# Order of value units and linears on TensorE in the sample-attention stage of a hybrid decoder step

## The chip, the cores and the metric

One NeuronCore of a Trainium2 chip runs the whole kernel. The metric is the device time of one execution in microseconds; lower is better.

## The reference, cut to what matters

Two layers are computed for a prompt of 512 tokens and for 8 sample tokens with the same weights. The sample tokens attend to a paged cache of 4,096 positions each; the change lies where their probabilities are multiplied with the cached values, and where branch B's projection (`w_pb`) and the gates (columns of `w_in`) are computed.

```python
def mla_sample_attn(q_nope, q_rope, ckv_new, kr_new, ckv_past, kr_past, w_uk, w_uv):
    ...
    pr = jax.nn.softmax(sc, axis=-1).astype(ckv_past.dtype)
    o_lat = (jnp.einsum('bhts,bsr->bthr', pr[..., :npast], ckv_past)
             + jnp.einsum('bhts,bsr->bthr', pr[..., npast:], ckv_new))
    o = jnp.einsum('bthr,rhd->bthd', o_lat, w_uv)
    ...

def merge_and_ffn(x, h_a, h_b, h_c, gate, p):
    gates = jax.nn.sigmoid(gate.astype(jnp.float32)).astype(x.dtype).reshape(b, t, N_BRANCH, D_MODEL)
    mix = (gates[:, :, 0] * (h_a @ p['w_pa'])
           + gates[:, :, 1] * (h_b @ p['w_pb'])
           + gates[:, :, 2] * (h_c @ p['w_pc']))
    ...
```

## The kernel before

All 520 tokens lie along the free axis in two halves of 260, and a linear takes a weight slab of 128 output columns through TensorE in three passes (high by high, low by high, high by low parts); ScalarE and VectorE split each slab that a DMA brought. A value unit is 128 rows by 4 pages of 256 values: four DMAs of 128 KB load it into a slot of a ring (11 slots for the first 33 units, 9 for the other 31), and eight TensorE instructions read it. `values(col)` takes two units, and a layer has 64. SyncE's queue loads the even units and GpSimd's queue the odd ones, each once the unit that held the slot was read. In the stage that the change touches, TensorE goes eight times through the same turn: four units, the linear P1c (4 slices of weights, 256 KB), four units, the linear g1(c+1) (8 slices, 512 KB). Only the last turn differs: there the seventh and eighth unit come behind the gate linear.

Of the kernel before, what the change touches and what calls it, by code (L numbers as in the profile page):

```python
# [140 lines left out]
def nk_of(name):  # L141

    if name[:2] in ("uv", "uk"):
        return 2
    if name[:2] == "dn":
        return min(8, KF - 8 * int(name[3]))
    return {"q": 3, "P": 4}.get(name[0], 8)
# [33 lines left out]
class Signals:  # L181
# [16 lines left out]
    def mark(self, key, event=None, by=1):  # L198

        sem = self.sem(key)  # L200
        self.count[key] += by
        self.last = (key, self.count[key])
        if event is not None:
            layer = -1 if event.split()[0] in ("raw", "whi", "wlo") else self.layer
            assert (layer, event) not in self.at, event
            self.at[layer, event] = self.last
        return sem, by
# [4 lines left out]
    def upto(self, event, layer=None):  # L212

        if not self.known:
            return self.sem("pages_loaded"), 16
        layer = self.layer if layer is None else layer
        key, value = self.known[layer, event] if (layer, event) in self.known else self.known[-1, event]
        return self.sem(key), value
# [187 lines left out]
def trunk(nc, a, known):  # L406

    groups, slabs, narrow = plan()
    first_bank, before, ahead = places(groups, narrow)
    si = {n: i for i, (n, _) in enumerate(slabs)}  # L410
    NS = len(slabs)
    stack = ExitStack()
    with stack:
# [5 lines left out]
        def sb(name, shape, dt=F32):  # L419
            size = int(np.prod(shape[1:])) * mybir.dt.size(dt)  # L420
            t = nc.alloc_sbuf_tensor_at(name, shape, dt, offset=cursor[0])
            cursor[0] += (size + 31) // 32 * 32
            top[0] = max(top[0], cursor[0])
            return t
# [4 lines left out]
        hh, hl = sb("hh", [128, KD, T], F32R), sb("hl", [128, KD, T], F32R)  # L429
# [190 lines left out]
        def bank(g, b=0):  # L620
            return PS[:, first_bank[g] + b, :]
# [15 lines left out]
        def slab(name, hi):  # L637

            nk = nk_of(name)
            i, n = S.layer * NS + si[name], slab_columns(name)  # L640
            return (wh[i % W_RING][:, 0:n] if hi else wl[i % RAW_RING][:, 0:n]).rearrange("p (k m) -> p k m", k=nk)
# [1252 lines left out]
        def _(pe):  # L1894
# [4 lines left out]
            def begin(g):  # L1899

                assert groups[done_groups[0]] == g, (g, groups[done_groups[0]])
                for held in before[g]:
                    pe.wait_ge(*upto(last_read(held)))
                if S.layer:
                    for held in ahead[g]:
                        pe.wait_ge(*upto(last_read(held), S.layer - 1))
                done_groups[0] += 1

            def passes(out, w, x, k, first, last):

                pe.matmul(out, w[0], x[0], start=first, stop=False)  # L1911
                pe.matmul(out, w[1], x[0], start=False, stop=False)  # L1912
                return pe.matmul(out, w[0], x[1], start=False, stop=last)  # L1913

            def linear(g, parts, xh, xl, c0=0, full=T, ready=None, within={}):

                begin(g)  # L1920
                total = sum(nk_of(n) for n in parts)
                k0 = 0
                for n in parts:
                    pe.wait_ge(*upto(f"wlo {S.layer * NS + si[n]}"))
                    for k in range(nk_of(n)):
                        if ready:
                            pe.wait_ge(*upto(f"{ready}{k0}", S.layer - (ready == "lo h")))
                        w = [slab(n, True)[:, k, c0:c0 + 128], slab(n, False)[:, k, c0:c0 + 128]]
                        if full == T:
                            for b in range(2):  # L1930
                                c = slice(HT * b, HT * b + HT)
                                ins = passes(bank(g, b)[:, 0:HT], w, [xh[:, k0, c], xl[:, k0, c]], k0, k0 == 0, k0 == total - 1)
                        else:
                            ins = passes(bank(g)[:, 0:full], w, [xh[:, k0, 0:full], xl[:, k0, 0:full]], k0, k0 == 0, k0 == total - 1)
                        if k0 in within:
                            within[k0]()
                        k0 += 1
                    if n != parts[-1]:
                        ins.then_inc(*mark("slab_read", f"read {n}"))
                ins.then_inc(*mark("group_ready", f"pe {g}"))  # L1940
# [36 lines left out]
            for l in range(DEPTH):  # L1977
# [28 lines left out]
                for i, g in enumerate(("v01", "v23")):  # L2006
# [5 lines left out]
                    for b in range(2):  # L2012
                        c = slice(128 * (2 * i + b), 128 * (2 * i + b) + 128)
# [164 lines left out]
                def turn_scores(c):  # L2178

                    begin(f"pt{c}n")  # L2180
                    pe.wait_ge(*upto(f"exps {c}"))
                    for q in range(4):
                        ins = turn(bank(f"pt{c}n")[:, 128 * q:128 * q + 128], scs[:, 512 * c + 128 * q:512 * c + 128 * q + 128])
                    ins.then_inc(*mark("group_ready", f"pe pt{c}n"))

                def values(col):

                    c = col // 4
                    pe.wait_ge(*upto(f"free pt{c}n"))
                    for g in range(2):  # L2190
                        u = 2 * col + g
                        pe.wait_ge(*upto(f"values {u}"))
                        for bj in range(4):
                            r = slice(32 * bj, 32 * bj + 32)
                            ins = pe.matmul(bank("O")[r, 256 * g:256 * g + 256], pT[c % 2][:, col % 4, r],  # L2195
                                            vpg[VALUE_SLOT[u]][:, bj, :], start=False, stop=u == 63)
                        if u < 63:
                            ins.then_inc(*mark("values_read", f"read V{u}"))
                    if col == 31:
                        ins.then_inc(*mark("group_ready", "pe O"))  # L2200
# [28 lines left out]
                for n, name in enumerate(KEY_FILLERS):  # L2229
                    begin(name)  # L2230
                    pe.wait_ge(*upto(f"wlo {l * NS + si[name]}"))
                    for k in range(8):
                        for b in range(2):
                            c = slice(HT * b, HT * b + HT)
# [22 lines left out]
                for k in range(8):  # L2257
# [5 lines left out]
                    for b in range(2):  # L2263
                        c = slice(HT * b, HT * b + HT)
# [9 lines left out]
                for c in range(8):  # L2274
                    if c < 7:
                        turn_scores(c + 1)
                    values(4 * c)
                    values(4 * c + 1)
                    if c == 2:
                        begin("bb")  # L2280
                        pe.wait_ge(*upto("lf"))
                        for p in range(2):
                            for n in range(4):
                                ins = pe.matmul(bank("bb", p)[:, 128 * n:128 * n + 128], ztok[:, n, 128 * p:128 * p + 128], tri[:, :], start=True, stop=True)
                        ins.then_inc(*mark("group_ready", "pe bb"))
                    pe.wait_ge(*upto("lo hb3"))
                    linear(f"P1{c}", [f"P1{c}"], brh[1], brl[1])
                    values(4 * c + 2)
                    if c < 7:
                        values(4 * c + 3)  # L2290
                        linear(f"g1{c + 1}", [f"g1{c + 1}"], hh, hl)
                    else:
                        linear("g00", ["g00"], hh, hl)
                        values(4 * c + 3)

                def gate(j, m, within={}):
                    linear(f"g{j}{m}", [f"g{j}{m}"], hh, hl, within=within)
# [167 lines left out]
            for b in range(2):  # L2465
                c = slice(HT * b, HT * b + HT)
# [222 lines left out]
```

## Time and profile before

| | |
|---|---|
| Time, median of 3 runs | 2049.99 us (2043.17 to 2050.4) |
| Time of the profiled execution | 2047.62 us |
| Its span | 2045.9 us |
| TensorE busy | 2019.8 us (99%) |
| VectorE / ScalarE / GpSimd busy | 1046.3 / 716.5 / 279.1 us |
| Share of TensorE in the chain that ended last | 94% |
| Moved by DMA | 322.44 MB, mean 158 GB/s |

The span is the time between the first and the last instruction in the profile. A share of busy time is a mean over the whole span; the stage that the change touches runs from about 319 to 425 us in the first layer and from about 1328 to 1435 us in the second. "Matmul ends are modelled" in the profile, so spacings are read from the starts.

### The profile page before, as it was taken

The numbers are of one execution on the slowest core, as the hardware profiler recorded it, in microseconds if no ns is written. First come the engines' busy times: TensorE is split into PE (matmuls) and PEld (weight loads), VectorE is DVE, ScalarE is ACT, GpSimd is POOL, SyncE is SP. The second block draws the span as 40 slices with busy tenths as digits, with TensorE's granted clock in tenths as the row PEclk, the third lists the DMA queues.
The fourth block names the chain that finished last, engine by engine and source line by source line (L and its number), as shares of the span: only waits on it lengthen the run. The fifth ranks groups of instructions, "written<-read, shape, count | busy, mean of one in ns | idle before, by whom it ended". The sixth has DMA issues, their size and how long they took to land.

```text
span 2045.9 us, 49885 instructions
## 1 busy us (share of the span) xinstructions
PE 2019.8 (99%) x21040; PEld 1917.4 (94%) x21040; DVE 1046.3 (51%) x1605; ACT 716.5 (35%) x1127; POOL 279.1 (14%) x520
## 2 busy tenths in 40 slices
PE   8999999999999999999999999999999999999998
PEld 8998888889999999999999988888899999999998
DVE  6776423366656444433367754234675654444324
ACT  4454114265333222222235531323653332222221
POOL 0003455600000000000000044555000000000000
PEclk9999999999999999999999999999999999999999
DMA  6417999942432333333353299999224333232332
GB/s 219 136 56 244 301 355 337 348 159 66 131 107 85 94 91 94 93 88 94 97 174 108 86 304 301 335 344 354 83 66 135 104 92 95 85 95 91 96 88 76
DMA packets 165557, 322.44 MB, mean 158 GB/s; under 512 B 24419, under 2 KB 104854, under 8 KB 164822
## 3 DMA queue, kind: packets, MB, share of 16 engines
q10 hardware_dynamic: 46944, 147.87, 23.4%
q1 hardware_dynamic: 93814, 100.04, 14.9%
q0 software_dynamic: 24576, 71.34, 10.0%
q8 instruction: 166, 2.72, 0.5%
q14 instruction: 57, 0.47, 0.1%
HBM read 307.08 MB, written 12.08 MB: 156 GB/s over the span
## 4 chain that ended last, share of the span: by engine, by line
PE 94%; DVE 2%; DMA 2%; ACT 1%; issue 1%; SPq 0%; ACTq 0%; DVEq 0%
PE PS L1911 28%; PE PS L1913 27%; PE PS L1912 27%; PE PS L2165 3%; PE PS L2195 3%; PE PS L1964 2%; PE PS L2170 1%; DMA raw<-in_wpack 1%; DMA vpg<-in_cache_vals 1%; PE PS L2221 0%; PE PS L2363 0%; PE PS L1950 0%; PE PS L1971 0%; DMA xT<-in_x_t 0%; DVE kxl L704 0%
## 5 line engine op out<-in xcount | busy, mean ns | idle before, releaser
L1911 PE MATMUL PS<-hh,wh 128*128 128x260 f32 x3008 | 863.2, 287 | 6.6 <-DVE wl L697 5.3
L1913 PE MATMUL PS<-hl,wh 128*128 128x260 f32 x3008 | 851.1, 283 | 0.0
L1912 PE MATMUL PS<-hh,wl 128*128 128x260 f32 x3008 | 850.1, 283 | 0.0
L1911 PEld LDWEIGHTS PS<-hh,wh 128*128 128x128 f32 x3008 | 567.9, 189 | 21.1 <-issue 6.9
L1913 PEld LDWEIGHTS PS<-hl,wh 128*128 128x128 f32 x3008 | 568.1, 189 | 0.0
L1912 PEld LDWEIGHTS PS<-hh,wl 128*128 128x128 f32 x3008 | 567.7, 189 | 0.2
L697 DVE TENSOR_TENSOR wl<-raw,wh 128x1024 fp32r<-128x1024 f32 (+4 forms) x326 | 351.0, 1078 | 314.8 <-ACT wh L1448 313.8
L1448 ACT ACTIVATE wh<-raw 128x1024 fp32r<-128x1024 f32 (+4 forms) x326 | 304.2, 937 | 490.2 <-PE PS L1913 476.4
L1911 PE MATMUL PS<-fh,wh 128*128 128x260 f32 x704 | 199.3, 283 | 0.0
L1913 PE MATMUL PS<-fl,wh 128*128 128x260 f32 x704 | 198.7, 282 | 0.0
L1912 PE MATMUL PS<-fh,wl 128*128 128x260 f32 x704 | 198.6, 282 | 0.0
L2639 POOL DMA_DIRECT2D vpg<-in_cache_vals x256 | 137.4, 537 | 87.3 <-PE PS L2195 56.8
L1912 PEld LDWEIGHTS PS<-fh,wl 128*128 128x128 f32 x704 | 132.6, 188 | 0.1
L1913 PEld LDWEIGHTS PS<-fl,wh 128*128 128x128 f32 x704 | 132.6, 188 | 0.0
L1911 PEld LDWEIGHTS PS<-fh,wh 128*128 128x128 f32 x704 | 132.5, 188 | 0.1
L1644 ACT ACTIVATE gsig<-gsig 128x520 f32<-128x520 f32 x48 | 30.6, 638 | 223.6 <-DVE gsig L1088 223.5
L1381 DVE TENSOR_TENSOR fsig<-PS,rs 128x520 f32<-128x520 f32 x44 | 30.8, 699 | 135.6 <-PE PS L1913 135.3
L2611 POOL DMA_DIRECT2D kx_most<-in_cache_keys x14 | 7.6, 546 | 660.8 <-issue 660.0
L1869 ACT ACTIVATE fsig<-fsig 128x520 f32<-128x520 f32 x44 | 28.2, 640 | 196.2 <-DVE fsig L1381 196.2
L2630 POOL DMA_DIRECT2D kpg<-in_cache_keys x112 | 60.1, 537 | 268.0 <-issue 214.4
L1088 DVE TENSOR_TENSOR gsig<-PS,rs 128x520 f32<-128x520 f32 x48 | 33.6, 699 | 123.1 <-PE PS L1913 122.3
L1913 PE MATMUL PS<-ml,wh 128*128 128x260 f32 x256 | 72.3, 283 | 0.0
(362 smaller groups left out, 2991.3 us busy)
## 6 DMA issues: line engine op xcount, KB each, us to landing
raw<-in_wpack ACTq DMA_DIRECT2D x238, 512.0 KB, 3.6
vpg<-in_cache_vals SPq DMA_DIRECT2D x256, 128.0 KB, 6.0
vpg<-in_cache_vals POOLq DMA_DIRECT2D x256, 128.0 KB, 5.4
kpg<-in_cache_keys SPq DMA_DIRECT2D x224, 144.0 KB, 4.5
kpg<-in_cache_keys POOLq DMA_DIRECT2D x112, 144.0 KB, 4.7
ky<-in_cache_keys POOLq DMA_DIRECT2D x96, 144.0 KB, 4.1
raw<-in_wpack ACTq DMA_DIRECT2D x48, 256.0 KB, 3.0
raw<-in_wpack ACTq DMA_DIRECT2D x16, 384.0 KB, 3.2
```

Source lines behind the costliest of these rows:

```text
L697: dve.tensor_tensor(wl[s][:, 0:n], raw[s][:, 0:n], wh[k % W_RING][:, 0:n].bitcast(F32), ALU.subtract).then_inc(*mark("w_low_ready", f"wlo ...
L1088: dve.tensor_tensor(halves(gsig[m % 2][:, :]), pair(f"g{j}{m}"), halves(rs[:, :]), ALU.mult).then_inc(*mark("gate_scaled", f"gate {j}{m}"))
L1381: dve.tensor_tensor(halves(fsig[f % 2][:, :]), pair(f"gt{f}"), halves(rs[:, :]), ALU.mult).then_inc(*mark("gate_scaled", f"scaled {f}"))
L1448: act.activation(wh[k % W_RING][:, 0:n], raw[k % RAW_RING][:, 0:n], ACT.Copy).then_inc(*mark("w_high_ready", f"whi {k}"))
L1911: pe.matmul(out, w[0], x[0], start=first, stop=False)
L1912: pe.matmul(out, w[1], x[0], start=False, stop=False)
L1913: return pe.matmul(out, w[0], x[1], start=False, stop=last)
L1964: return pe.transpose(out, in_, ident[0:n, 0:n])
L2165: ins = pe.matmul(out[32 * bj:32 * bj + 32, q, :], qlz[:, kk, 120 * g + 32 * bj:120 * g + 32 * bj + 32], pages[:, :, PAGE * kk:PAGE * kk + ...
L2195: ins = pe.matmul(bank("O")[r, 256 * g:256 * g + 256], pT[c % 2][:, col % 4, r], vpg[VALUE_SLOT[u]][:, bj, :], start=False, stop=u == 63)
L2630: pool.dma_start(key_page(w, bj, q), a["cache_keys"][bass.ds(l, 1), bass.ds(numbers[4 * q + bj], 1), :, :].rearrange("a n p c -> p (a n c) ...
L2639: pool.dma_start(vpg[VALUE_SLOT[u]][:, bj, :], a["cache_vals"][bass.ds(l, 1), bass.ds(numbers[4 * q + bj], 1), :, :].rearrange("a n p r -> ...
```

## The change

TensorE's order alone is changed; the loads, the slots and the programs of the other engines stay as they are. From the second turn on, all eight units of a turn are read in one go, and P1c and g1(c+1) (g00 in the last turn) follow back to back. The first turn stays as it was: four units, P10, four units, g11.

```diff
                 for c in range(8):
                     if c < 7:
                         turn_scores(c + 1)
-                    values(4 * c)
-                    values(4 * c + 1)
+                    for col in range(2 if c == 0 else 4):
+                        values(4 * c + col)
                     if c == 2:
                         begin("bb")
                         pe.wait_ge(*upto("lf"))
...
                     pe.wait_ge(*upto("lo hb3"))
                     linear(f"P1{c}", [f"P1{c}"], brh[1], brl[1])
-                    values(4 * c + 2)
-                    if c < 7:
-                        values(4 * c + 3)
-                        linear(f"g1{c + 1}", [f"g1{c + 1}"], hh, hl)
-                    else:
-                        linear("g00", ["g00"], hh, hl)
-                        values(4 * c + 3)
+                    if c == 0:
+                        values(2)
+                        values(3)
+                    name = f"g1{c + 1}" if c < 7 else "g00"
+                    linear(name, [name], hh, hl)
```

## Rows read from the trace of the kernel before

**Rows 1.** Timeline of TensorE around one burst: start, length in us, instruction.

```profile
323.59 0.28 PE L1913 MATMUL PS<-hbl,wh 128*128 128x260 f32 x1
323.80 1.93 PE L2195 MATMUL PS<-vpg,pT 128*32 128x256 f32 x32
325.66 0.39 PE L1911 MATMUL PS<-hh,wh 128*128 128x260 f32 x1
325.89 0.28 PE L1912 MATMUL PS<-hh,wl 128*128 128x260 f32 x1
326.01 0.28 PE L1913 MATMUL PS<-hl,wh 128*128 128x260 f32 x1
```

**Rows 2.** Stretch of one turn: busy us by engine, clock, DMA share, GB/s.

```profile
386.00:399.00 13.00, 13.00 (x140) 10.84 (x140) 5.92 (x11) 2.21 (x3) 8.59 (x16) 1.00 1.06 369
```

**Rows 3.** The tile of the value pages: waits of its instructions, and landing times.

```profile
  DMA vpg<-in_cache_vals: 1.1, 1
DMA to landing us min/median/max: 2.0/5.5/11.7
```

## The prediction

> TensorE bounds the kernel where the change acts: it is busy for all 13.00 us of a turn at full clock, while the DMA engines are full too, at a share of 1.06 and 369 GB/s [rows 2]. A turn wants eight units of 512 KB and 768 KB of weights, about 5.0 MB, in 13.0 us, which is 383 GB/s, a little over what the DMA gives; the lead of the ring at the start of the stage covers the rest, and TensorE waited for a value page just once, for 1.1 us, in the whole run [rows 3].
>
> The change removes no work. It joins bursts: 17 in a layer become 9. A burst starts 0.21 us behind the linear's last matmul, where matmuls follow each other in 0.12 us, and the linear's first matmul behind it takes 0.23 us until the next one [rows 1]. A join so saves 0.09 and 0.11 us, 0.20 us; 8 joins in two layers are 3.2 us, all on TensorE's path.
>
> Against that, the second half of each burst is wanted about 3 us earlier (the P1 linear stood before it), in the last turn up to 9 us earlier, and with 9 slots a burst of eight empties nearly the whole ring. Refilling eight units at 369 GB/s takes about 11.4 us, the weights 2.1 us and the first landing 2.0 us [rows 2, 3], 15.5 us in all, against about 16 us from the first read of one burst to the last read of the next. So I expect no steady starving, only a wait of about 1 us a layer, mostly at the last burst: 2 us. The sum is 3.2 less 2, a gain of 1 us.
>
> The strongest way to the other side: the slots come free in clumps, the DMA idles before each burst and can't catch up, and each of the 14 joined bursts waits some 2 us for pages, which with the saving taken off gives about 2075 us.
>
> I predict 2049 us, 2041 to 2062 us, with chances of 0.05 for faster by over 0.5%, 0.80 for within 0.5% and 0.15 for slower.

## The result and the profile after

The kernel became slower, by about half a percent.

| | before | after |
|---|---|---|
| Time, median of 10 runs each | 2048.16 us (2043.17 to 2050.98) | 2056.00 us (2053.21 to 2066.17) |
| Ratio after / before, 95% interval | | 1.0055 [1.0043, 1.0068] |
| Span of the profiled execution | 2045.9 us | 2055.0 us |
| TensorE busy | 2019.8 us (99%) | 2022.1 us (98%) |
| Bytes moved | 322.44 MB | 322.44 MB |
| Stage, layer 1: first burst to the first transposition behind g00 | 318.85 to 425.44 = 106.59 us | 314.65 to 427.52 = 112.87 us |
| Stage, layer 2 | 1326.14 to 1434.06 = 107.92 us | 1331.94 to 1443.81 = 111.87 us |

The ratio is taken over all the runs; the two medians alone stand 7.84 us apart, 0.38%.

The two stages are 10.2 us longer, and the profiled span 9.1 us. The rest is spread: the first burst comes 4.2 us earlier in the profile after, and the work between the two stages takes 904.4 us where it took 900.7, with more stretches at half TensorE clock.

The page of the kernel after, first the chain that ended last by engine, then the group of the value matmuls (busy us, mean ns, idle before them and what ended it):

```profile
PE 90%; DMA 3%; DVE 2%; issue 2%; ACT 1%; SPq 1%; ACTq 0%; POOLq 0%; POOL 0%; DVEq 0%
...
L2195 PE MATMUL PS<-vpg,pT 128*32 128x256 f32 x1024 | 62.8, 382 | 11.3 <-DMA vpg<-in_cache_vals 11.3
```

TensorE was 94% of that chain before and is 90% now; DMA has 3% of it where it had 2%, and the loads of value pages make 3% where they made 1%. The value matmuls, which had no place among the costly groups of before, stand there for their waits.

The tile of the value pages after, which answers to [rows 3]: what its instructions waited for (us, times), and the landing times.

```profile
  PE PS L2195: 57.2, 17
  issue: 35.8, 70
  DMA vpg<-in_cache_vals: 21.1, 24
...
DMA to landing us min/median/max: 2.0/5.4/11.8
```

One wait of 1.1 us has become 24 entries with 21.1 us. Matmuls and weight loads are both counted in them and overlap, so lost time is better read from the length of the stage. The landings themselves are as before (median 5.4 against 5.5 us): the transfers did not become slower.

TensorE's timeline after, the last burst of layer 1 (start, length, instruction, idle before it and what ended it):

```profile
410.70 2.37 PE L2195 MATMUL PS<-vpg,pT 128*32 128x256 f32 x40
413.23 0.64 PE L2195 MATMUL PS<-vpg,pT 128*32 128x256 f32 x8 [0.16 <-DMA vpg<-in_cache_vals]
414.20 0.64 PE L2195 MATMUL PS<-vpg,pT 128*32 128x256 f32 x8 [0.34 <-DMA vpg<-in_cache_vals]
416.70 0.64 PE L2195 MATMUL PS<-vpg,pT 128*32 128x256 f32 x8 [1.86 <-DMA vpg<-in_cache_vals]
```

Five of the eight units are there; the sixth, seventh and eighth are each waited for. Stretches of the kernel after (start and end in us, length, busy us of TensorE's matmuls, its weight loads, VectorE, ScalarE and GpSimd, then clock, DMA share, GB/s): turn 4 (turns are counted from 0), the last burst, and the 3.4 us behind it.

```profile
368.96:383.79 14.83, 13.27 (x142) 10.94 (x141) 3.92 (x6) 2.22 (x3) 8.59 (x16) 1.00 1.07 373
...
410.70:418.00 7.30, 4.94 (x71) 2.43 (x71) 3.05 (x6) 4.32 (x8) 0.00 (x0) 1.00 0.76 279
418.00:421.40 3.40, 3.40 (x18) 3.40 (x17) 1.74 (x5) 1.26 (x2) 0.00 (x0) 0.51 0.00 0
```

Turn 4 takes 14.83 us with the DMA full at 1.07 and 373 GB/s and TensorE idle for 1.56 us. [rows 2] lie in turn 5 of the kernel before: there TensorE was busy for the whole 13.00 us beside an equally full DMA, and its turn 4 took 13.18 us in the same way. Behind the last burst the clock is granted at half, 0.51.

### The profile page after: what moved, and what is told of

The parts are those of the page before. It is cut to its first block, busy times and chain, and to the rows that moved or that the text cites. A ratio compares the mean times of both kernels' runs of the same rounds, so it can differ in the third digit from the quotient of the medians.

```text
span 2055.0 us, 49885 instructions
## 1 busy us (share of the span) xinstructions
PE 2022.1 (98%) x21040; PEld 1920.8 (93%) x21040; DVE 1046.5 (51%) x1605; ACT 716.3 (35%) x1127; POOL 279.1 (14%) x520
## 2 busy tenths in 40 slices
DMA packets 165557, 322.44 MB, mean 157 GB/s; under 512 B 24419, under 2 KB 104854, under 8 KB 164822
## 4 chain that ended last, share of the span: by engine, by line
PE 90%; DMA 3%; DVE 2%; issue 2%; ACT 1%; SPq 1%; ACTq 0%; POOLq 0%; POOL 0%; DVEq 0%
PE PS L1911 27%; PE PS L1913 26%; PE PS L1912 26%; PE PS L2165 3%; DMA vpg<-in_cache_vals 3%; PE PS L2195 1%; PE PS L1964 1%; PE PS L2170 1%; SPq L2566 1%; PE PS L2221 0%; PE PS L2361 0%; PE PS L1950 0%; PE PS L2323 0%; PE PS L2341 0%; PE PS L1971 0%
## 5 line engine op out<-in xcount | busy, mean ns | idle before, releaser
L2195 PE MATMUL PS<-vpg,pT 128*32 128x256 f32 x1024 | 62.8, 382 | 11.3 <-DMA vpg<-in_cache_vals 11.3
```

## Experiments

In all of them "before" was run beside the kernel on the same chip; its median there was 2047.04 us for the last turn alone and for half of the columns, and 2049.06 us for the other four. The stage is measured as above, from the first burst to the first transposition behind it.

| Kernel | Ratio to before [95%] | Median us | Stage, layer 1 / 2, us |
|---|---|---|---|
| the change | 1.0055 [1.0043, 1.0068] | 2056.00 | 112.87 / 111.87 |
| the change, half of the pages | 0.9958 [0.9945, 0.9971] | 2042.84 | 104.00 / 104.00 |
| order of before, half of the pages | 0.9979 [0.9970, 0.9988] | 2045.44 | 106.55 / 106.55 |
| the change, half of each page's columns | 0.9968 [0.9955, 0.9981] | 2042.13 | 104.44 / 105.06 |
| the change with one more slot | 1.0007 [0.9994, 1.0019] | 2049.59 | 108.90 / 107.80 |
| the change, last turn put back | 1.0013 [1.0001, 1.0025] | 2051.83 | 109.99 / 111.69 |
| the last turn alone changed | 1.0040 [1.0027, 1.0053] | 2056.85 | 113.40 / 113.11 |

The traces split each stage in two: up to the start of the last turn's first burst, and from there to the first transposition (us; layer 1, layer 2; one profiled execution of each kernel).

| Kernel | Up to the last turn | Last turn |
|---|---|---|
| before | 93.69, 93.68 | 12.90, 14.24 |
| the change | 96.05, 96.85 | 16.82, 15.02 |
| the change, half of the pages | 91.68, 91.69 | 12.32, 12.31 |
| order of before, half of the pages | 93.68, 93.69 | 12.87, 12.86 |
| the change, half of each page's columns | 91.69, 92.74 | 12.75, 12.32 |
| the change with one more slot | 96.56, 95.49 | 12.34, 12.31 |
| the change, last turn put back | 97.12, 98.82 | 12.87, 12.87 |
| the last turn alone changed | 94.85, 93.68 | 18.56, 19.43 |

Against its own run with half of the pages the change lost 9.5 us before the last turn of the two layers and 7.2 us in it.

### Half of the pages, in either order

```diff
-                        for bj in range(4):
+                        for bj in range(0 if VALUE_HOLDER[u] is None else 2, 4):
```

In both load loops; `VALUE_HOLDER[u]` is None where a unit is the first in its slot.

> The changed order, but from the second load of a slot on only two of a value unit's four pages are brought (the other two keep what an earlier unit left there, so the sample output is computed from wrong values; all else is the same). Theory 1, the bursts of eight outrun the supply of value pages: TensorE's waits for pages vanish and only the saved joins are left, so about 3 us under the kernel before, 2045 us, and within 0.3% of the same cut made in the order of before, on its lower side. Theory 2, the new order itself costs the time (linears back to back and their weight slabs, clock, the work behind the stage), whatever the pages do: 8 us over the kernel before stays, about 2056 us.

> The order of before with the same cut, two of four pages from the second load of a slot on (sample output from wrong values). TensorE waited 1.1 us for pages in the whole run of before, so both theories expect 2046 to 2049 us. It is the ground on which the cut in the changed order is to be read: theory 1 wants the changed order 1 to 4 us below this one, theory 2 wants it 8 us above.

Theory 1 holds. In the changed order the waits for pages are gone, and so is the loss: 0.9958 against 0.9979 for the order of before with the same cut, 0.21% in favour of the change (the two intervals just touch). Two turns of the changed order with half of the pages, columns as above:

```profile
386.02:398.87 12.85, 12.85 (x141) 11.07 (x140) 5.92 (x12) 2.23 (x3) 4.30 (x8) 1.00 0.69 227
398.87:411.28 12.41, 12.41 (x137) 10.66 (x136) 6.27 (x13) 6.47 (x8) 4.31 (x8) 1.00 0.76 254
```

A turn takes 12.85 us with TensorE busy throughout and the DMA at 0.69. The stage takes 104.00 us in each layer against 106.55: 2.55 us for 8 joins, 0.32 us each. The order of before also gained 0.21% from the cut (3.6 us by the medians) and at 2045.44 us came out just under the 2046 to 2049 us expected; its stage in layer 2 shows 1.4 us of that, and the rest was not followed up.

### Half of each page's columns: bytes or issues

```diff
-                            sp.dma_start(vpg[VALUE_SLOT[u]][:, bj, :],
-                                         a["cache_vals"][bass.ds(l, 1), bass.ds(numbers[4 * q + bj], 1), :, :].rearrange("a n p r -> p (a n r)")).then_inc(
+                            sp.dma_start(vpg[VALUE_SLOT[u]][:, bj, 0:KVR if VALUE_HOLDER[u] is None else KVR // 2],
+                                         a["cache_vals"][bass.ds(l, 1), bass.ds(numbers[4 * q + bj], 1), :, 0:KVR if VALUE_HOLDER[u] is None else KVR // 2].rearrange("a n p r -> p (a n r)")).then_inc(
...
```

The same in GpSimd's loads.

> The changed order, with every DMA of a value unit still issued, but from the second load of a slot on each brings only 128 of a page's 256 columns (the other half keeps what an earlier unit left, so the sample output is computed from wrong values). Half the bytes, the same number of issues. Theory 2a, the bytes in flight make the pages late (a landing takes 5.5 us in the median where the shortest takes 2.0): the waits vanish as they did with half the pages, 2041 to 2046 us. Theory 2b, it is the issue of the loads, above all GpSimd's, which needs about 2.7 us for a unit of four: the waits for pages stay, 2052 to 2057 us.

2042.13 us, as theory 2a has it: with all issues kept and half of the bytes, the loss is gone and 3.1 us of waits in 4 entries are left. The tile of the value pages in that run (waits in us and times, landing):

```profile
  DMA vpg<-in_cache_vals: 3.1, 4
...
DMA to landing us min/median/max: 1.7/3.3/8.1
```

### One more slot

```diff
-FIRST_SLOTS, LATER_SLOTS = (7, 8, 0, 1, 2, 3, 4, 5, 6, 9, 10), (0, 1, 2, 3, 4, 5, 6, 9, 10)
-VALUE_SLOT = [FIRST_SLOTS[u % 11] if u < 33 else LATER_SLOTS[(u - 33) % 9] for u in range(64)]
+FIRST_SLOTS, LATER_SLOTS = (7, 8, 0, 1, 2, 3, 4, 5, 6, 9, 10, 11), (9, 10, 11, 0, 1, 2, 3, 4, 5, 6)
+VALUE_SLOT = [FIRST_SLOTS[u % 12] if u < 33 else LATER_SLOTS[(u - 33) % 10] for u in range(64)]
...
+        cursor[0] = sample_at
+        vpg.append(sb("vpg11", [128, 4, KVR]))
...
+                sp.wait_ge(*upto("pe P17"))
                 sp.dma_start(wuvf[:, :, :], ...)
-                sp.wait_ge(*upto("pe P17"))
```

> The changed order with one more slot in the ring of value units (12 for the first 33 units, 10 for the others; the load of w_uv, which uses that room later, moves behind P17). Theory 1c, it is the ring, 9 slots for a burst of eight, that lets the DMA stand idle: a unit of 512 KB more in advance takes about 1.4 us off every burst that waited, 3 to 6 us in all, 2050 to 2053 us. Theory 1d, the DMA rate alone sets the end (5.0 MB a turn against 369 GB/s) and the slots don't matter: at most one unit's 1.4 us a layer comes off, 2053 to 2056 us.

2049.59 us, ratio 1.0007: more came off than theory 1c wanted. With the same bytes this edit takes 0.48% of the loss of 0.55% away. The waits in the tile's view fall to a third of the 21.1 us, and the stages to 108.90 and 107.80 us, 8.0 us less together than with the change:

```profile
  DMA vpg<-in_cache_vals: 6.3, 4
```

The edit makes two changes, though, and the run does not tell them apart: one more slot, and the load of `w_uv` (512 KB) behind P17. With the change that load is issued at 407.1 us in layer 1, ahead of the last value pages (GpSimd's last at 409.7 us), and is on its way until 417.7 us, through the whole of the last burst; here it is issued at 420.4 us. By the table of the two parts nearly all of the gain, 7.2 of 8.0 us, came in the last turn, where both act, and up to there the stages are nearly as long as with the change (96.56 and 95.49 us). So theory 1c, the ring, is not shown.

### The last turn put back, and the last turn alone

Put back:

```diff
-                    for col in range(2 if c == 0 else 4):
+                    for col in range(4 if 0 < c < 7 else 2):
                         values(4 * c + col)
...
+                    if c == 7:
+                        values(30)
                     name = f"g1{c + 1}" if c < 7 else "g00"
                     linear(name, [name], hh, hl)
+                    if c == 7:
+                        values(31)
```

> The changed order with the last turn put back (units 56 to 59, P17, units 60 and 61, g00, units 62 and 63). Theory 1a, the ring of 9 slots starves in the middle of the stage and the waits of turns 4 to 6 alone make most of the loss: waits for pages of 4 to 5 us a layer stay, less 12 joins of 0.2 us, so 5 to 7 us over the kernel before, about 2055 us. Theory 1b, only the last burst is at fault, since its pages are wanted 9 us earlier with no work left to hide them: the loss vanishes, 2046 to 2048 us.

2051.83 us, between the two: 1.0013, so by the timed runs the joined bursts of turns 1 to 6 make a small part of the loss, and neither theory holds alone. Their waits are real (15.6 us in 18 entries, against 21.1 in 24), but 12 joins at 0.32 us pay 3.8 us of them back:

```profile
  DMA vpg<-in_cache_vals: 15.6, 18
```

The profiled execution of this kernel shows stages 7.2 us longer than before, more than the 2.7 us (0.13%) that the timed runs lost; it took 2054.39 us, above its median. How much these turns lose is open between the two.

The other half, with the order of before in turns 0 to 6:

```diff
-                    values(4 * c)
-                    values(4 * c + 1)
+                    for col in range(4 if c == 7 else 2):
+                        values(4 * c + col)
...
-                    values(4 * c + 2)
                     if c < 7:
+                        values(4 * c + 2)
                         values(4 * c + 3)
                         linear(f"g1{c + 1}", [f"g1{c + 1}"], hh, hl)
                     else:
                         linear("g00", ["g00"], hh, hl)
-                        values(4 * c + 3)
```

> The order of before with the last turn alone changed (units 56 to 63 in one burst, then P17 and g00). Theory 3a, the last burst is one late burst among several: in the trace of before unit 63 landed 99.0 and unit 62 at 101.2 us behind the stage's first burst in the two layers, the joined burst wants them at about 97 us, so 2 to 4 us a layer are lost and 0.6 us of joins saved: 3 to 6 us in all, 2051 to 2055 us. Theory 3b, the last burst makes most of the loss (the change with its last turn put back came to within 0.13% of before): 8 us or more, 2056 us and above.

2056.85 us, ratio 1.0040: theory 3b. One changed turn of eight, alone, costs 0.40% where the whole change costs 0.55% (by the medians 9.8 us and 7.8 us), and with the 0.13% of the others the two parts add up to 0.53%. This is not its share within the whole change: there, by the table of the two parts, more was lost before the last turn than in it. TensorE's timeline of that kernel in layer 1, the end of the last burst and the first matmuls of P17, and below it two stretches (columns as above):

```profile
408.62 2.18 PE L2195 MATMUL PS<-vpg,pT 128*32 128x256 f32 x32
412.81 1.07 PE L2195 MATMUL PS<-vpg,pT 128*32 128x256 f32 x16 [2.01 <-DMA vpg<-in_cache_vals]
414.66 1.94 PE L2195 MATMUL PS<-vpg,pT 128*32 128x256 f32 x16 [0.78 <-DMA vpg<-in_cache_vals]
416.52 0.58 PE L1911 MATMUL PS<-hbh,wh 128*128 128x260 f32 x1
416.91 0.42 PE L1912 MATMUL PS<-hbh,wl 128*128 128x260 f32 x1
417.12 0.42 PE L1913 MATMUL PS<-hbl,wh 128*128 128x260 f32 x1
417.34 0.42 PE L1911 MATMUL PS<-hbh,wh 128*128 128x260 f32 x1
```

```profile
407.00:414.00 7.00, 4.83 (x63) 2.89 (x61) 1.17 (x2) 4.32 (x8) 0.41 (x1) 1.00 1.00 352
414.00:421.00 7.00, 6.34 (x37) 5.16 (x38) 3.63 (x9) 1.26 (x2) 0.00 (x0) 0.51 0.06 23
```

The DMA is full (1.00, 352 GB/s) while TensorE idles for 2.2 us of 7.0, and behind that the matmuls of P17 follow each other in 0.21 to 0.22 us where 0.12 us is usual, at a granted clock of 0.51. The expectation had priced the waits at 2 to 4 us a layer and left the clock out; the stages came out 6.9 and 6.6 us longer than the 106.55 us of the old order without waits, although 2 joins a layer were saved. 1.2 us of the 6.9 were lost before the last turn, in turns that this edit leaves alone.

## Why the prediction was wrong

The main cause: value pages land too late for bursts of eight, the last burst of a layer among them. The change moves the reading of pages ahead of the linears that used to cover their transfer, while the ring of slots and the DMA stay as they are. The kernel took 2056.00 us instead of 2048.16, ratio 1.0055 [1.0043, 1.0068]. With half of the pages' bytes the changed order lost nothing: it was 0.21% faster than the old order with the same cut and below the kernel before (0.9958). The forecast was 2049 us, a gain of 1 us; the measured time lies in its range of 2041 to 2062 us, but on the other side.

- **TensorE and DMA both full in a turn: right.** The trace of before showed 13.00 us of TensorE in a turn of 13.00 us beside a DMA at 369 GB/s. The changed kernel shows the DMA just as full (373 GB/s in turn 4, counted from 0) and TensorE idle for 1.56 of 14.83 us.

- **What a join saves: right in kind, too small.** The prediction read 0.20 us from the spacing of starts on both sides of one burst. Where pages are no limit, the stage is 104.00 us instead of 106.55, so 0.32 us a join and 5.1 us in the two layers instead of 3.2. The spacings at the borders leave out what a split burst loses within itself: in the traces two bursts of four units take 1.86 us each, from their start to the next linear's, and one of eight 3.59, which is 0.13 us less.

- **No steady starving, 1 us a layer: wrong, and this step turned the sign.** The prediction set 15.5 us for refilling eight units against 16 us until they are read, and so put the waits before the last burst at next to nothing. Against the run with half of the pages the two stages lost 8.9 and 7.9 us, 4.4 and 5.2 of them before the last burst began; the longest turn took 15.20 us where 12.85 would do. In its sum the prediction took the shortest landing, 2.0 us, although the same line of the profile gave a median of 5.5 us. With the median the sum is 19 us, which doesn't fit into 16, but it would ask for 3 us in every turn, more than any lost. A margin of 0.5 us between two estimates could not carry the word "no". The sum also left out when slots come free: when turn 3 of layer 1 began, GpSimd's loads had waited 6.9 us for units to be read (6.0 before); in that turn the DMA ran at a share of 0.85 and 278 GB/s only (0.89 and 291 before), and in turns 4 and 5 TensorE waited for pages.

- **The last burst: its mechanism was named, its price was too small.** The prediction said that the last pages are wanted up to 9 us earlier and gave this most of its 1 us a layer. Changing that turn alone cost 0.40%, some 8 us (9.8 us by the medians); within the whole change the last turn lost 4.5 and 2.7 us in the two layers. Here is the line of GpSimd's value loads in the stage of layer 1 of the kernel before (count, shortest, median and longest issue in ns, first and last start in us), the landings of that stage, and TensorE's last turn in that layer:

```profile
L2639 POOL DMA_DIRECT2D vpg<-in_cache_vals x108: 536/536/547, 320.5 to 411.3; - x108
DMA to landing us min/median/max: 2.0/5.6/10.7
```

```profile
412.54 1.95 PE L2195 MATMUL PS<-vpg,pT 128*32 128x256 f32 x32
417.50 1.07 PE L2195 MATMUL PS<-vpg,pT 128*32 128x256 f32 x16
424.44 1.07 PE L2195 MATMUL PS<-vpg,pT 128*32 128x256 f32 x16
```

  The last page is issued at 411.3 us and lands, at the median of that stage, 5.6 us later, at about 417. The old order reads that unit from 424.9 us, behind the last two linears, P17 and g00. The joined burst would read it from 412.54 plus seven units of 0.46 us, at 415.8. By the median that is only 1.1 us late, no more than the prediction had. The landings of the very last loads say more: in layer 1 unit 63 landed 99.0 us behind the stage's first burst, at 417.9, and in layer 2 unit 62 at 101.2 us, which is 1427.3, where the joined burst would read it from about 1422.6. That makes 2.1 and 4.7 us. With the last turn alone changed, the last burst took 7.9 and 8.9 us instead of the 3.6 us without waits. No work is left to hide the difference, and every wait there goes to the end, since P17 and g00 (9.0 us together) now stand behind it.

- **The clock: missing from the sum.** With the last turn alone changed, TensorE stood still in the last burst and then ran at a granted clock of 0.51, the lower of its two levels (1.2 of 2.4 GHz): P17 and g00 took 11.2 and 11.1 us from the last value matmul to the next transposition, where the run with half of the pages took 9.0, so 2.1 us a layer more. With the whole change it was 1.5 us in layer 1 and nothing in layer 2, where waits of 0.49 and 1.77 us in the last burst were not followed by a lower clock. The Trainium skill, page "TensorE: Matmul & The Clock Gate", section "HAM oscillation — how this bites in real kernels", describes a kernel whose matmuls wait for a DMA, whose clock falls in the wait, and whose next matmuls start slow. The trace agrees in the order of events, 0.51 behind the burst; the single waits here are shorter than that kernel's.

- **The strongest way to the other side: right in direction, too high.** It had every joined burst wait 2 us, 2075 us in all. Some bursts found all their pages: the 14 lost 16.7 us together, clock included, 1.2 us each, and the joins paid back 5.1 us.

- **Issue or bytes.** GpSimd issues a value unit's four loads in 2.3 us and starts one every 2.6 us, so its queue was a rival. With all issues kept and half of each page's columns the kernel took 2042.13 us, 0.9968 [0.9955, 0.9981]: it is the bytes and not the number of issues, with a landing of 3.3 us in the median instead of 5.4.

- **Work behind the stage: a term left out.** From the first transposition behind the stage to branch A's first projection the changed kernel takes 15.1 us where 14.1 were taken before, in both layers. 0.6 us of it belongs to the new order: the kernel before read two units behind g00, and while it did VectorE got on with the gate; now TensorE waits for VectorE's last step on the attention output. The wait stands in both layers, and in every run that reads no units behind g00, with half of the pages too; no run that reads units there has it.

```profile
430.04 1.32 PE L2381 MATMUL PS<-gq,gk 64*32 64x32 f32 x128 [0.61 <-DVE Oacc L1184]
```

What stays open: the other 0.4 us there, which the old order with half of the pages shows too (12.6 us from the matmuls of that line on, where the kernel before took 12.2), and how the loss divides. With the last turn put back to four units, P17, two units, g00 and two units, the kernel lost 0.13% [0.01, 0.25] by its times, but its trace shows stages 7.2 us longer. With one more slot in the ring and all the bytes the kernel was level (1.0007 [0.9994, 1.0019]), but that edit also moved a load of 512 KB, `w_uv`, out of the way of the last pages, and 7.2 of the 8.0 us that its stages gained came in the last turn; whether the slot or that load did it was not tested.

## What to carry to other kernels

Grouping instructions that read streamed data saves their switches (0.32 us each here) but moves deadlines, and the price is read unit by unit from the trace of before: when the loads of a burst landed, each by its own landing and not by the shortest or the median, against the start at which the new order reads them. Look at the last burst of a stage, where no work is left between the wait and the end (that one turn alone cost 0.40% here), then at the turns in which the loads wait for slots and the DMA is not full, since the turns behind them pay. Look also at what else is on the DMA when the last pages come; here it was a load of 512 KB that is first used some 20 us later, though what it cost was not tested. The Trainium skill, page "DMA: Bandwidth & Descriptors", section "Rules for kernel authors", puts it as issuing early, computing, and waiting late; this change waited earlier, and lost 0.55%.

## What was not expected of the hardware

With the last turn alone changed, waits of at most 2.0 us each between value matmuls in the last burst were followed by a TensorE clock of 0.51, at which the linear's matmuls followed each other in 0.21 to 0.22 us instead of 0.12. The clock stood at half for 6.8 us in each layer from within that burst on. So a stall's price can be more than its own length: there bursts that came out 4.3 and 5.3 us longer were followed by 2.1 us of lost time in the linears.
